# Sum of squares of RMSNorm in a hybrid encoder layer: six tiles' squares into TensorE directly and two as one sum of VectorE, where five were summed by VectorE

### Which function is being tuned?

```python
mod = cond @ ada_w[l] + ada_b[l]                  # cond = silu(c)
sh1, sc1, g1, sh2, sc2, g2 = jnp.split(mod, 6, axis=-1)
h = modulate(rms_norm(x, norm_mix_g[l]), sh1, sc1)
proj = h @ w_in0

def rms_norm(x, gain, eps=RMS_EPS):
    xf = x.astype(jnp.float32)
    y = xf * lax.rsqrt(jnp.mean(xf * xf, axis=-1, keepdims=True) + eps)
    return (y * gain.astype(jnp.float32)).astype(x.dtype)
```

### What does the change do?

ACT no longer hands five tiles to DVE. The squares of tiles 0, 1, 4, 5, 6 and 7 go to PE one by one, and DVE makes a single addition, of tiles 2 and 3. PE so takes seven operands and not four. It takes those of tiles 0 and 1 ahead of the sum of the condition, and `ssq_mm` now counts every operand, since ACT waits on it to reuse a slot: tile 4 goes into slot 0 (when tile 0's products are done), tile 5 into slot 1, tile 6 into slot 3 (when DVE has added it), and tile 7 into slot 0 again, when tile 4's products are done. Ln waits for all seven.

```diff
-SUMMED = 5
+SQ_SLOT = (0, 1, 2, 3, 0, 1, 3, 0)
...
             for t in range(KT):
                 act.wait_ge(sem(f"x_in{t // 2}"), 16)
-                need(act, "sq_sum", t - 3)
-                act.activation(sqt[:, (t - 1) % 3 + 1 if t else 0, :], X[:, t, :], ACT.Square).then_inc(sem("sq"), 1)
+                if t == 6:
+                    act.wait_ge(sem("sq_sum"), 1)
+                elif t > 3:
+                    act.wait_ge(sem("ssq_mm"), (1, 2, 0, 4)[t - 4])
+                act.activation(sqt[:, SQ_SLOT[t], :], X[:, t, :], ACT.Square).then_inc(sem("sq"), 1)
...
-            act.wait_ge(sem("ssq_mm"), 1)
+            act.wait_ge(sem("ssq_mm"), KT - 1)
...
-            for t in range(1, SUMMED):
-                dve.wait_ge(sem("sq"), t + 1)
-                need(dve, "sq_sum", t - 1)
-                dve.tensor_tensor(sqt[:, 0, :], sqt[:, 0, :], sqt[:, (t - 1) % 3 + 1, :], ALU.add).then_inc(sem("sq_sum"), 1)
+            dve.wait_ge(sem("sq"), 4)
+            dve.tensor_tensor(sqt[:, 2, :], sqt[:, 2, :], sqt[:, 3, :], ALU.add).then_inc(sem("sq_sum"), 1)
...
+            def square_sum(t):
+                for hf in range(2):
+                    last = mm(ps[:, 4 + hf, :], ones, sqt[:, SQ_SLOT[t], hf * HALF:(hf + 1) * HALF], start=(t == 0), stop=(t == KT - 1))
+                last.then_inc(sem("ssq_mm"), 1)
+
+            for t in range(2):
+                pe.wait_ge(sem("sq"), t + 1)
+                square_sum(t)
             pe.wait_ge(sem("cond"), 2)
             for k in range(KT):
                 last = mm(ps[:, k // 4, k % 4 * P:(k % 4 + 1) * P], ones, junk[:, k * P:(k + 1) * P], start=(k % 4 == 0))
             last.then_inc(sem("cond"), 1)
-            for t in range(SUMMED - 1, KT):
-                if t < SUMMED:
-                    pe.wait_ge(sem("sq_sum"), SUMMED - 1)
-                else:
-                    pe.wait_ge(sem("sq"), t + 1)
-                for hf in range(2):
-                    last = mm(ps[:, 4 + hf, :], ones, sqt[:, 0 if t < SUMMED else (t - 1) % 3 + 1, hf * HALF:(hf + 1) * HALF],
-                              start=(t < SUMMED), stop=(t == KT - 1))
-            last.then_inc(sem("ssq_mm"), 1)
+            pe.wait_ge(sem("sq_sum"), 1)
+            square_sum(2)
+            for t in range(4, KT):
+                pe.wait_ge(sem("sq"), t + 1)
+                square_sum(t)
```

### What did one profiled run look like?

One profiled execution on the slowest core, in us unless ns is written; L12 is line 12 of the kernel. 1 busy time (PEld: TensorE's weight loads), 2 busy tenths in 40 slices (PEclk: granted clock), 3 DMA queues, 4 the chain that ended last, 5 costly groups with the idle time before them and its releaser, 6 DMA issues.

```text
span 590.9 us, 10459 instructions; the slowest of 8 cores (582.7 to 590.9 us)
## 1 busy us (share of the span) xinstructions
PE 554.1 (94%) x3915; PEld 491.8 (83%) x3915; DVE 419.1 (71%) x843; ACT 324.4 (55%) x606; POOL 214.9 (36%) x164
## 2 busy tenths in 40 slices
PE   2779999999999999999999999999989889999996
PEld 2468888888888879888989889888988789999994
DVE  2386789787346877896789778885652347888886
ACT  4553534230446988688767977775732274444441
POOL 0000032313055574472637464655000045444441
PEclk9966999999999999999999999999999999999999
DMA  8988379986560002000200001000407299999920
GB/s 247 336 290 229 131 204 288 294 250 188 165 179 0 11 2 72 1 10 1 73 1 3 1 11 64 0 3 1 109 1 213 58 300 339 337 345 340 340 82 35
DMA packets 16545, 82.01 MB, mean 139 GB/s; under 512 B 1648, under 2 KB 2416, under 8 KB 13680
## 3 DMA queue, kind: packets, MB, share of 16 engines
q1 hardware_dynamic: 16496, 81.34, 44.2%
HBM read 80.81 MB, written 0.52 MB: 138 GB/s over the span
## 4 chain that ended last, share of the span: by engine, by line
PE 83%; DVE 8%; ACT 3%; issue 3%; DMA 2%; SPq 0%; DVEq 0%; ACTq 0%
PE ps L1205 79%; PE ps L1300 2%; DMA X<-xF 2%; DVE sh L897 2%; DVE XR L904 1%; PE ps L1507 1%; DVE Pm L935 1%; DVE kk L779 1%; DVE t L781 1%; DVE y L1104 0%; PE ps L1363 0%; ACT pe L466 0%; ACT L596 0%; ACT HI L365 0%; DVE LO L714 0%
## 5 line engine op out<-in xcount | busy, mean ns | idle before, releaser
L1199 POOL TENSOR_TENSOR dlo<-slot,dhi 128x1024 fp32r<-128x1024 f32 x22 | 52.2, 2374 | 113.7 <-ACT dhi L639 113.7
L1205 PEld LDWEIGHTS ps<-h,slot 128*128 128x128 f32 x704 | 82.0, 190 | 3.6 <-issue 1.7
L1205 PE MATMUL ps<-h,slot 128*128 128x130 f32 x704 | 82.5, 275 | 1.5 <-DVE h L1069 1.5
L489 ACT ACTIVATE XR<-ps 128x512 fp32r<-128x512 f32 x144 | 78.4, 594 | 7.2 <-PE ps L1205 6.0
L689 DVE SCALAR_TENSOR_TENSOR junk<-adat,cond 128x1024 f32<-128x1024 f32 x40 | 58.0, 1450 | 9.6 <-DMA adat<-adaw 7.2
L897 DVE SCALAR_TENSOR_TENSOR sh<-sh,pend,ps 64x64 f32<-64x64 f32 x128 | 35.6, 278 | 33.5 <-PE ps L1205 30.6
L1205 PE MATMUL ps<-XR,Pm 128*128 128x256 f32 (+1 forms) x320 | 54.2, 291 | 0.2 <-DVE XR L904 0.2
L1113 POOL TENSOR_TENSOR wlo<-wraw,whi 128x1024 fp32r<-128x1024 f32 x7 | 18.1, 2587 | 97.1 <-ACT whi L353 97.1
L1205 PE MATMUL ps<-HI,whi 128*128 128x512 f32 x144 | 46.9, 408 | 4.4 <-DVE LO L714 4.4
L1205 PE MATMUL ps<-LO,whi 128*128 128x512 f32 x144 | 46.2, 403 | 0.0
L1205 PE MATMUL ps<-HI,wlo 128*128 128x512 f32 x144 | 46.1, 402 | 0.0
(11 more groups left out here) (244 smaller groups left out, 1314.1 us busy)
## 6 DMA issues: line engine op xcount, KB each, us to landing
slot<-wffn SPq DMA_DIRECT2D x22, 1536.0 KB, 26.4
adat<-adaw SPq DMA_DIRECT2D x40, 512.0 KB, 6.6
wring<-wown SPq DMA_DIRECT2D x5, 1024.0 KB, 7.0
wraw<-wpre SPq DMA_DIRECT2D x9, 512.0 KB, 8.4
X<-xF SPq DMA_DIRECT2D x4, 1024.0 KB, 12.0
adas<-adaw SPq DMA_DIRECT2D x8, 512.0 KB, 14.1
wo<-wout SPq DMA_DIRECT2D x4, 1024.0 KB, 6.4
con<-consts SPq DMA_DIRECT2D x1, 736.0 KB, 8.7
```

The costliest lines, as they stand in the source:

```text
L489: act.activation(XR[:, 4 * g + 2 * b:4 * g + 2 * b + 2, :, :].rearrange("p a b c -> p (a b c)"), ps[:, 2 * g + b, :], ACT.Copy).then_inc(s ...
L1199: pool.tensor_tensor(dlo[:, f % 4, :], slots[f % RING][:, 2 * D:], dhi[:, f % 4, :].bitcast(F32), ALU.subtract).then_inc(sem("dlo"), 1)
L1205: return pe.matmul(dst, lhsT, rhs, start=start, stop=stop, skip_group_check=True)
```

### What were the times without the change?

| | us |
|---|---|
| median of 2 runs | 613.25 |
| the two runs | 592.87 and 633.63 |
| profiled execution | 592.84 |
| its span, slowest core (core 2) | 590.9 |
| fastest cores (5 and 6) | 582.7 |
| PE busy | 554.1 |
| DVE busy | 419.1 |
| ACT busy | 324.4 |
| POOL busy | 214.9 |

### What was predicted before the run?

TensorE's path was taken to bound the kernel, so an earlier start there reaches the end: 592.84 us less 0.5 (squares end sooner) and 1.2 (clock returns sooner in the dense part) gives 591.1 us, range 588.0 to 594.0.

### Did it help?

About level: a run takes 0.24% less time than it did.

The changed kernel takes 591.58 us (median of 29 runs) where the kernel before takes 592.90 us (28 runs); the ratio is 0.9976, 95% interval 0.9970 to 0.9983, so the change gives 1.4 us (1.0 to 1.8), a quarter of a per cent. The forecast was 591.1. Some runs of either kernel, at 616 us and more, had cores at a lower clock; they are in the counts and medians, and the ratio leaves them out. The direction, the size and what stands on the path came as predicted; the two terms of the sum did not. The squares gave more than the 0.5 us set for them, and the return of the clock gave next to nothing of its 1.2.

A forecast was written before the change was run, and what follows sets the result against it.

The forecast's parts named there:

- What bounds: Whole kernel: TensorE sets the pace once it has weights and activations, so an earlier start there passes to the end.
- PE's start: Start of the squares on core 2: PE's first product at about 10.13 us, not at 11.49.
- PE's work and the first rise of the clock: Squares on PE: 14.3 us of work at full clock plus H/2, ending at 27.2 against 27.76; gain 0.5 us.
- H: Start of PE's work: time it first works at the half clock; taken as 5.5 us, bounds 3.0 and 6.1.
- The return of the clock in the dense part: Dense part: full clock back after 3.7 us, not 6.1; gain 1.2 us, bounds 1.5 gained to 1.5 lost.
- the sign that I had named: Dense part, slowest core: return term wrong if half clock ends no sooner than 53.6 us by more than the start's shift.
- A full clock from the first record: Rival, squares: H = 0, squares end at 24.4, gain 3.3 us, time 589.5; chance 0.06.
- The early return on all cores: Rival, dense part: all eight cores regain the clock early like core 5, gain 0.5 + 7.7 us, time 584.6; chance 0.06.
- Nothing moves: Rival: ScalarE's later tail eats the 0.5 us and the clock's return stays where it is; 592.8 us; chance 0.14.
- slower: Rival, squares: they stay at the half clock, H 9.6 us, ending at 29.2; time 594.3 us; chance 0.12.
- The Trainium skill's advice: Ahead of the squares: by that rule alone PE's idle wait of 3.15 us is the prize, time 589.7 us.
- The cost of the half clock: On PE: a microsecond at the half clock costs half a microsecond, which reaches the end whole.

The follow-up runs named there:

- e2_own_slot: Changed kernel with a separate buffer for tile 7's square, so ScalarE needn't wait for PE's product of tile 4; 608.89 against 610.07 us, ratio 0.9972.
- e1_cond_first: Changed kernel with PE's sum of the condition again ahead of the products of tiles 0 and 1, seven operands kept; 609.96 against 610.07 us, ratio 1.000.
- e10_before_keep: Kernel before the change plus four products that nobody reads, between and behind the shift's steps, to hold the clock; 585.40 against 592.84 us, ratio 0.9881.
- e11_keep_clock: Changed kernel plus four products that nobody reads, between and behind the shift's steps; 584.03 against 592.84 us for the kernel before, ratio 0.9852.
- e12_changed: The changed kernel as it is, run again on the chip of e10_before_keep; 591.74 against 592.84 us for the kernel before, ratio 0.9977.
- first two groups: The first eight of twelve experiments, four on each of two chips; the kernel before took 610.07 and 610.13 us there.
- e3_keep_clock: Changed kernel plus four products that nobody reads, two between the shift's steps and two behind the second; 601.30 against 610.07 us, ratio 0.9856.
- third group: The last four of twelve experiments, on a chip of their own; the kernel before took 592.84 us there.
- e6_late_start: Changed kernel with one more copy of the sum of squares on ScalarE ahead of Ln, delaying the dense part; 609.87 against 610.13 us.
- e4_pairs: Changed kernel with DVE also summing tiles 4 and 5, and 6 and 7, so PE takes five operands; 606.42 against 610.07 us, ratio 0.9948.

### Why the prediction held, point by point

**What bounds.** Right. PE's start and work set the end of the squares, and all that stands behind moved with it. e2_own_slot shows that ScalarE's later tail is covered. The last square was forecast at 21.9 and came at 22.06, in part by luck: core 5 started 0.9 us later than the forecast had PE start, and its clock rose sooner.

**PE's start.** Forecast 10.13 for core 2, which started at 10.63; the mean of the cores is 10.24. But the slowest core is another one, where the constants landed later and PE started at 11.05. e1_cond_first shows that this earlier start is what the gain hangs on.

**PE's work and the first rise of the clock: the first mis-sized term,** 0.5 us forecast, 1.3 to 1.4 measured. Its two factors were both too dear. A record costs 0.430 us at the full clock (20 of them take 8.75 us with an end of 0.16 us), not 0.445, since my figure shared the batch's end out over the records: 28 x 0.015 = 0.4 us. And the clock rose about 4.2 us after the first product on core 5, 3.0 to 6.0 over the cores and 4.9 on the mean, not 5.5: 0.3 us. (These are estimates from how long the first eight records take, 5.1 to 6.6 us where the full clock would need 3.6.) With both, core 5 comes out as 11.05 + 28 x 0.430 + 1.8 + 4.2/2 = 27.0, where the shift starts at 26.95. Taking the long end of H for the slowest core was not borne out: of the two cores with the latest starts, core 7, with an H of 6.0, did end its squares last, but core 5, with 4.2, made the time. The forecast also compared with core 2 alone, while the old order has cores on which the squares take up to 10.2 us (e10_before_keep).

**The return of the clock in the dense part: the second term,** 1.2 us forecast, nothing found. The clock was to return 3.7 us after the first back-to-back pair of blocks begins, where it took 6.1 on core 2. In the changed kernel's profile it took 3.1 to 3.3 us on cores 0, 3, 4 and 7, but 5.8 on cores 1, 5 and 6, and the slowest core is one of these; in the kernel before it was 5.4 to 6.1 on all six slow cores. So the argument from 3.0 to 4.5 us elsewhere held on four cores and failed on those that make the time: for H I had taken the long end because the slowest of eight counts, and here the middle. On most cores the clock came back 20.5 us after it had fallen, before and after the change; on the slowest core 17.6 us of dense work run at the half clock in place of 18.0, worth 0.2 us. By the sign that I had named, an end sooner than 53.6 by more than the shift of the start (0.6 us), 52.6 passes by 0.4 us, but that is far from the 2.4 us forecast. e10_before_keep against e11_keep_clock gives the same 1.4 us without any such stretch. The bound that I set (from 1.5 us lost to 1.5 gained) held it, the value did not. That the sum came within 0.5 us of the result is thus in part two errors that cancel.

**The rivals.** A full clock from the first record: the clock was up about 3.0 us after it at the earliest, so no. The early return on all cores did not come, one core of the profile had it. Nothing moves, and slower: outside the interval. The Trainium skill's advice in Perfetto Trace Analysis, Optimization Strategies, to optimise the engines on which the matmul engine waits would have given 3.15 us; the runs give 1.4, and e1_cond_first, which takes the wait away by giving PE the work, gives nothing.

**The cost of the half clock,** half of its length and whole to the end: right within a microsecond or so. With the clock held by fillers, the time falls by 7.1 to 7.4 us (by the ratios, against e2_own_slot and e12_changed) for 15 to 18 us of the dense part at 1.2 GHz.

### What carries over to other kernels?

Removing a wait of PE by giving PE the work was a trade at par here; what paid was that PE could start on early operands while it would have idled. Before tuning such an edge, look at the granted clock behind it: here 15 to 18 us of the dense part ran at 1.2 GHz after a thin stretch, and four products that nobody reads were worth five times the change. When a forecast rests on one core of eight, take the same moment from all of them first: they differed by more than the effect.

### What did the runs show of the hardware that I had not expected?

On the chips of the first two groups the granted clock fell to 0.81 at about 472 to 484 us and stayed there to the end, as in the third row of e3_keep_clock above; 0.81 is neither of the two levels seen elsewhere. It makes these kernels some 17 us longer (610.1 against 592.9 for the kernel before), and by as much for each kernel that ran on both kinds of chip; the profiles of the first result and of the third group don't show it there.

It does not come at a fixed time. In all eight profiles that have it, it comes in the FFN, whose first products start at 463 to 476 us, and it comes sooner in the kernels that get there sooner. Nor does it take all cores: it comes for cores 0 and 1, 2 and 3, 4 and 5, or 6 and 7 together, within 0.3 us of each other, 7 to 9 us after the later one of the two has begun the FFN. In e6_late_start core 3 began it at 467.96 and core 2 at 474.50, and the clock of both fell at 483. Some pairs escape. In e4_pairs all did but cores 2 and 3; the first four cores:

```profile
core 0: 587.6 us, clock 0.981
core 1: 580.3 us, clock 0.992
core 2: 603.4 us, clock 0.946
core 3: 599.8 us, clock 0.950
```

The five pairs that escaped in the two profiles with such pairs all had one core 5.5 us or more ahead of the other; but two pairs with such a distance did not escape (6.5 us in e6_late_start, 7.8 in e2_own_slot), so this is no rule yet.

The Trainium skill, TensorE: Matmul & The Clock Gate, Part 1, describes a 13/16 clock that takes a whole die once three of its cores run dense matmuls. The value agrees, 0.8125. The extent does not: in e4_pairs two of a die's four cores kept the full clock while the two others had 0.81. What sets it off in the FFN, and not in the dense part from 35 us on, was not tried.

Cores also differ in the moments at which their clock changes between 1.2 and 2.4 GHz, and a shift of the start by 0.85 us (e6_late_start) brought an early return to five cores, 14 us or more before the other three. What decides this was not settled.
